# ScalarE issues the x loads from the fourth block on, and the four query weight panels are loaded later, in a fused transformer layer on 8 cores

## The chip, the cores and the metric

One Trainium2 chip, all 8 cores. Each core has five engines with an instruction queue each: TensorE (PE), VectorE (DVE), ScalarE (ACT), GpSimd (POOL) and SyncE (SP). Here SP issues transfers only, POOL issues transfers only (those that cast float32 to bfloat16), and PE, DVE and ACT compute. The cores don't exchange data; a pair of them works on one batch element, each on half of its rows. The metric is the device time in microseconds of the slowest core.

## The reference, cut to what matters

One diffusion trunk layer over x (4 x 4096 x 2048) with a context of 256 rows per batch element:

```
mod = silu(c) @ w_mod + b_mod                     # six vectors: shift, scale, gate, twice
h   = rms(x) * (1 + sc1) + sh1                    # the same for ctx, with its own vectors
proj = h @ w_in                                   # [query compression 512 | key/value 256 + 64 rotary | u | v | gates]
q   = rms(rms(qc) @ w_uq) with rotary             # 8 heads, 128 + 64 columns each
k,v = from rms(kvc) @ w_ukv, rms, rotary          # keys: 4096 latent rows and 256 context rows
attn = softmax(q k^T) v;  sgu = gelu(u) * (w_s norm(gelu(v)) + b_s)
x   = x + g1 * ((g_a * (attn @ w_a) + g_s * (sgu @ w_b)) @ w_out)
x   = x + g2 * swiglu(rms(x) * (1 + sc2) + sh2)
```

## The kernel before, in words

Each core runs these stages one after the other on PE: the first part of the modulation (to about 150 us of the trace), a stage over nine **blocks** of rows (about 165 to 752 us), the gating MLP (to about 980 us), attention (to about 2500 us), and gates, output projection and FFN. The change touches the block stage alone.

A block is 512 rows of x, or the 256 context rows. `TBS = [8, 4, 5, 6, 7, 0, 1, 2, 3]` is their order; block 8 is the context, blocks 4 to 7 are the rows of the core's partner, of which only keys and values are needed, and blocks 0 to 3 (`OWN`) are the core's own, which need queries too. `p` is a block's place in this order, so block 8 has p = 0, block 4 p = 1, block 5 p = 2, block 6 p = 3, block 7 p = 4 and block 0 p = 5.

**How a block runs.** For the block two places ahead, ACT takes the row sums of squares (`act_row`, line 1186) and DVE scales the rows into `xs` (`dve_row`, line 1452). For the block one place ahead PE transposes `xs` (`pe_tr`, line 761), and ACT and DVE write it out as `hTb`. For the block itself PE makes the key/value compression (`pe_kvm`, line 791), then runs "users": for each of the 8 heads h a key product (`k`, lines 829 and 830), and for four tiles of rows two value products each (`v`, lines 833 and 834). DVE copies each key product from PSUM to one of **three** buffers `KTs` (line 1513), ACT squares it for its norm (line 1241), SP stores the buffer to memory (line 542). DVE's copy for head h waits until the store of head h - 3 has landed. The value tiles have two buffers `Vs`, written by DVE (line 1519) and ACT (line 1247) and stored by SP (line 547). In an own block PE also makes the query compression (`pe_qc`, line 867), with the weight panels `qc` 0 and 1, and per head the query product (`pe_head`, lines 896 and 898), with the panels `uq` 0 and 1; DVE scales its two parts into two buffers each (`QNs`, `QRs`, lines 1555 and 1556), which SP stores (lines 651 and 653); the scaling for head h waits for both stores of head h - 2.

**The loads of x.** Rows come in tiles of 128 (1024 KB) in four buffers `xt`. In the code, `sp_x` waits until DVE has read the buffer's last content (`n_xs`) and issues the load on SP. SP issues the first three blocks' tiles ahead of its loop over the blocks. In its loop, in the block of place p, it issues the four tiles of place p + 3: in a block of keys and values between the stores of heads 3 to 6, in an own block (that is block 0 alone, since p + 3 < 9) ahead of all its stores. These are 24 loads, in blocks 8, 4, 5, 6, 7 and 0. They are used in the next block.

**The modulation panels.** The second part of the modulation is 64 panels (`mslot`, 512 KB each as bfloat16) in three buffers, which POOL loads (line 678) and PE multiplies between other work (`pe_panel`, line 842): 4 in block 8, 3 each in blocks 4 to 7, 12 in each own block. The load of panel i waits for the product of panel i - 3. POOL's list is in a fixed order; in it the loads of the four query weight panels `wsl` (line 682, 1024 KB each as bfloat16) stand between panels 7 and 8. They are first needed in block 0. The 4 panels `usl` of the gating MLP are issued in the same way in block 3, the last one.

Of the kernel before, what the change touches and what calls it, by code (L numbers as in the profile page):

```python
# [92 lines left out]
def build():  # L93
# [186 lines left out]
    OWN = list(range(4))  # L280
# [210 lines left out]
        return out  # L491


    def sp_x(sp, tb, a):
        i = ROW[tb, a]
        if i >= 4:
            sp.wait_ge(n_xs.s, n_xs[rows[i - 4]])
        src = ctxb[a * 128:(a + 1) * 128, :] if tb == 8 else xk[tb * 512 + a * 128: tb * 512 + (a + 1) * 128, :]
        sp.dma_start(out=xt[i % 4], in_=src).then_inc(xt_ld[i % 4].s, xt_ld[i % 4].up((tb, a)))

    def sp_cs(sp, tb):
        i = css.index(tb)
# [6 lines left out]
    def sp_prog(sp):  # L509
# [4 lines left out]
            sp.dma_start(out=dst, in_=src).then_inc(cst.s, cst.up(key))  # L514
        sp.dma_start(out=T2.rearrange("p a b -> p (a b)"), in_=bs_d).then_inc(T2_ld.s, T2_ld.up("T2"))
        for a in range(2):
            sp_x(sp, TBS[0], a)
        sp_cs(sp, TBS[1])
        for a in range(4):
            sp_x(sp, TBS[1], a)  # L520
        sp_cs(sp, TBS[2])
        for a in range(4):
            sp_x(sp, TBS[2], a)
        for p, tb in enumerate(TBS):
            tsl = slice(tb * 512, (tb + 1) * 512)
            if tb in OWN:
                sp.wait_ge(tr_ac.s, tr_ac[tb, 6])
                sp.wait_ge(tr_dv.s, tr_dv[tb, 7])
                sp.dma_start(out=hT_d[:, :, tsl].rearrange("j p t -> p j t"), in_=hT_of(tb)).then_inc(hT_st.s, hT_st.up(tb))
            if tb in OWN and p + 3 < 9:  # L530
                for a in range(4):
                    sp_x(sp, TBS[p + 3], a)
            if tb == 3:

                sp.wait_ge(tr_mm.s, tr_mm[3, 7])
                sp.wait_ge(hT_st.s, hT_st[0])
                sp.dma_start(out=hTc[0], in_=hT_d[:, :, 0:512].rearrange("j p t -> p j t")).then_inc(hTc_ld[0].s, hTc_ld[0].up(0))
            ntok = nt_(tb) * 128
            for h in range(H):
                i = HEAD[tb, h]  # L540
                sp.wait_ge(kn_cp.s, kn_cp[tb, h])
                sp.dma_start(out=KT_d[h, :, tb * 512:tb * 512 + ntok], in_=KTs[i % 3][:, 0:ntok]).then_inc(KT_st[i % 3].s, KT_st[i % 3].up((tb, h)))
                if h % 2 == 1 and h // 2 < nt_(tb):
                    a = h // 2
                    sp.wait_ge(v_lo.s, v_lo[tb, a])
                    sp.wait_ge(v_hi.s, v_hi[tb, a])
                    sp.dma_start(out=V_d[tb * 4 + a], in_=Vs[a % 2]).then_inc(V_st[a % 2].s, V_st[a % 2].up((tb, a)))
                if tb in OWN and h > 0:
                    sp_q(sp, tb, h - 1)
                if tb not in OWN and p + 3 < 9 and 3 <= h < 7:  # L550
                    sp_x(sp, TBS[p + 3], h - 3)
            if tb in OWN:
                sp_q(sp, tb, H - 1)
            if 3 <= p + 2 < 9:
                sp_cs(sp, TBS[p + 2])
# [118 lines left out]
    def wloadM(pool, i):  # L674

        if i >= ringM2.n:
            pool.wait_ge(mod_r.s, mod_r[i - ringM2.n])
        pool.dma_start(out=mslot2[i % ringM2.n], in_=w_m2[i]).then_inc(ringM2.sem(i), 16)

    def wloadW(pool, key, src):  # L680
        i = LW[key]
        pool.dma_start(out=wsl[i % ringW.n], in_=src).then_inc(ringW.sem(i), 16)
# [11 lines left out]
    def pool_prog(pool):  # L694
        for pn in range(16):
            if pn >= ringM1.n:
                pool.wait_ge(mod_w.s, mod_w[pn - ringM1.n])
            pool.dma_start(out=mslot1[pn % ringM1.n], in_=w_m1[pn]).then_inc(ringM1.sem(pn), 16)
            if pn == 7:
                pool.dma_start(out=wsTb, in_=wsT_d).then_inc(wsT_ld.s, wsT_ld.up("wsT"))  # L700
            if pn == 11:
                pool.dma_start(out=wkv, in_=w_kv.rearrange("(k p) n -> p k n", p=128)).then_inc(wkv_ld.s, wkv_ld.up("wkv"))
                pool.dma_start(out=wukv, in_=w_ukv.rearrange("(k p) n -> p k n", p=128)).then_inc(wukv_ld.s, wukv_ld.up("wukv"))
        for i in range(8):
            wloadM(pool, i)

        pool.wait_ge(mod_w.s, mod_w[15])
        for i in range(2):
            wloadW(pool, ("qc", i), w_p[i])
        for i in range(2):  # L710
            wloadW(pool, ("uq", i), w_uq[i])
        for i in range(8, 60):
            wloadM(pool, i)
        pool.wait_ge(n_xs.s, n_xs[3, 3])
        for i in range(4):
            pool.dma_start(out=usl[i], in_=w_p[2 + i]).then_inc(u_ld.s, u_ld.up(i))
        for i in range(60, 64):
            wloadM(pool, i)
        pool.wait_ge(q_mm.s, q_mm[3, H - 1])
        for i in range(4):  # L720
            wloadW(pool, ("v", i), w_p[6 + i])
        for tb in DB:
            for n in range(16):
                for q, w in enumerate(("ga", "gs", "b")):
                    wloadD(pool, (w, tb, n), w_g[n, q])
            for cb in range(4):
                for q in range(4):
                    wloadD(pool, ("o", tb, cb, q), w_o[cb, q])
            for f in range(44):
                for q, w in enumerate(("fa", "fb")):  # L730
                    wloadD(pool, (w, tb, f), w_f1[f, q])
            for cb in range(4):
                for fg in range(11):
                    wloadD(pool, ("f2", tb, cb, fg), w_f2[cb, fg])
# [536 lines left out]
    def act_block(act, tb):  # L1271
        p = TBS.index(tb)
        nxt = NXT.get(tb)
        nx2 = TBS[p + 2] if p + 2 < 9 else None
        act_kvsq(act, tb, 0)
        if nxt is not None:
            act_evict(act, nxt, 0)
        if nx2 is not None:
            act_row(act, nx2, 0)
        act_kvsq(act, tb, 1)  # L1280
        if nxt is not None:
            act_evict(act, nxt, 3)
        if nx2 is not None:
            act_row(act, nx2, 1)
        act_kvsq(act, tb, 2)
        act_kvroot(act, tb)
        if nxt is not None:
            act_evict(act, nxt, 6)
        if nx2 is not None:
            for a in range(2, nt_(nx2)):  # L1290
                act_row(act, nx2, a)
            act_root1(act, nx2)
        if tb not in OWN:
            for i in range(len(kv_users(tb))):
                act_user(act, tb, i)
            return
        for c in range(4):
            act_qcsq(act, tb, c)
        for h in range(H):
            act_user(act, tb, 2 * h)  # L1300
            act_user(act, tb, 2 * h + 1)
            if h > 0:
                act_hroot(act, tb, h - 1)
            act_hsq(act, tb, h)
        act_hroot(act, tb, H - 1)
# [621 lines left out]
```

## Time and profile before

| | |
|---|---|
| median of 3 runs | 4578.53 us (4572.96 to 4604.38) |
| the profiled execution | 4580.04 us, span of its slowest core 4578.3 us (core 0) |
| spans of the 8 cores | 4542.1 to 4578.3 us |
| PE, DVE, ACT busy, whole span | 90%, 33%, 28% |
| block stage, core 0 | 165.7 to 752 us; PE busy 407 of 586 us |
| lengths of blocks 8, 4, 5, 6, 7 | 43.2, 67.6, 43.9, 42.1, 44.9 us |
| lengths of blocks 0, 1, 2, 3 | 95.1, 75.9, 75.9, 97.7 us |

The lengths are measured on PE, from a block's first product (line 791) to the next block's. All of them are on the path that sets the end, since the stages follow each other on PE. A transfer's landing time runs from its issue to the moment when its last part has arrived. The DMA share of a stretch is the mean busy share of the core's 16 DMA engines.

### The profile page before, as it was taken

Reading aid. Unit: us, or ns where it says so; the run is one execution under the profiler, and the core shown is the slowest. Engines: PE = TensorE matmul, PEld = TensorE weight load, DVE = VectorE, ACT = ScalarE, POOL = GpSimd, SP = SyncE. Lnnn points to the kernel's source line nnn. Section 1 sums busy time; section 2 is a strip of 40 time slices with the busy share of each in tenths; the row PEclk is TensorE's granted clock in tenths of the full one; section 3 lists DMA queues with packets and bytes.
Section 4 is the critical chain, followed back from the end, with each engine's and each line's share of the span. In section 5 each row is a group of like instructions: output and inputs, shape, how many; then the busy total and the mean of one; then the engine's idle time right before and its main releaser. Section 6 shows DMA issues by size and latency. Waiting matters only on the chain.

```text
span 4578.3 us, 55602 instructions; the slowest of 8 cores (4542.1 to 4578.3 us)
## 1 busy us (share of the span) xinstructions
PE 4121.1 (90%) x20829; PEld 1914.3 (42%) x21229; DVE 1498.3 (33%) x1931; ACT 1262.5 (28%) x1576; POOL 262.2 (6%) x491
## 2 busy tenths in 40 slices
PE   1457786969999999999899999998999999999999
PEld 0223343434444444444444444443444444444444
DVE  0245542348888894112311010011112410101101
ACT  1344532229999994111200000000111210000000
POOL 1000010000000000000000000000000000000000
PEclk9868998989999999999999999999999999999999
DMA  9777887051111203344554444667434743443463
GB/s 191 164 185 209 177 182 150 20 121 56 45 32 32 63 3 109 71 81 85 158 103 74 78 79 74 152 117 191 83 71 86 175 74 74 76 81 74 88 143 87
DMA packets 204932, 470.92 MB, mean 103 GB/s; under 512 B 66592, under 2 KB 98688, under 8 KB 191616
## 3 DMA queue, kind: packets, MB, share of 16 engines
q0 software_dynamic: 72176, 271.35, 34.5%
q1 hardware_dynamic: 132496, 195.99, 13.3%
q8 instruction: 176, 2.88, 0.2%
q14 instruction: 84, 0.69, 0.1%
HBM read 664.11 MB, written 74.50 MB: 161 GB/s over the span
## 4 chain that ended last, share of the span: by engine, by line
PE 83%; DMA 6%; DVE 4%; issue 3%; ACT 2%; another core or an unknown queue 2%; DVEq 0%; SPq 0%; POOL 0%; ACTq 0%; POOLq 0%
PE pp L1133 13%; PE pp L1135 13%; PE pp L1150 13%; PE pp L1070 5%; PE pp L1023 5%; PE pp L1025 5%; PE pp L1072 5%; PE pp L1094 5%; PE pp L1046 3%; PE pp L1082 2%; PE pp L1045 2%; PE pp L976 2%; PE pp L996 2%; PE pp L1078 2%; PE pp L791 2%
## 5 line engine op out<-in xcount | busy, mean ns | idle before, releaser
L1340 ACT ACTIVATE PT<-pp,small,rk 128x1024 bf16<-128x1024 f32 x544 | 641.6, 1203 | 39.6 <-PE pp L1046 3.7
L1133 PE MATMUL pp<-hTd,dslot 128*128 128x512 bf16 x2760 | 636.6, 381 | 9.6 <-DVE hTd L1736 6.4
L1135 PE MATMUL pp<-hTd,dslot 128*128 128x512 bf16 x2756 | 632.0, 379 | 3.2
L1665 DVE TENSOR_TENSOR dacc<-dacc,PT 128x1024 f32<-128x1024 f32 x512 | 608.0, 1222 | 67.1 <-ACT PT L1340 50.1
L1150 PE MATMUL pp<-dslot,actT 128*128 128x512 bf16 x2760 | 605.2, 379 | 6.3 <-DVE actT L1745 3.4
L1745 DVE TENSOR_TENSOR actT<-pp,sg 128x512 bf16<-128x512 f32 x176 | 121.8, 692 | 1098.4 <-ACT sg L1412 1098.4
L1133 PEld LDWEIGHTS pp<-hTd,dslot 128*128 128x128 bf16 x2816 | 275.9, 98 | 340.9 <-issue 12.9
L1150 PEld LDWEIGHTS pp<-dslot,actT 128*128 128x128 bf16 x2816 | 275.4, 98 | 336.1 <-issue 4.3
L1135 PEld LDWEIGHTS pp<-hTd,dslot 128*128 128x128 bf16 x2816 | 275.6, 98 | 332.2
L1412 ACT ACTIVATE sg<-pp 128x512 bf16<-128x512 f32 x176 | 105.1, 597 | 1099.9 <-PE pp L1135 1099.9
L1023 PE MATMUL pp<-Qn,KTh 128*128 128x512 bf16 x1065 | 319.8, 380 | 23.0 <-DVE rk L1806 21.8
L1025 PE MATMUL pp<-Qr,krot 128*128 128x512 bf16 x1066 | 320.0, 380 | 1.2
L1070 PE MATMUL pp<-hTd,dslot 128*128 128x512 bf16 x1008 | 233.3, 383 | 5.0 <-DVE ats L1680 4.1
L692 POOL DMA_DIRECT2D dslot<-w_f x264 | 139.6, 533 | 1715.1 <-PE pp L1135 1150.3
L1094 PE MATMUL pp<-dslot,mgT 128*128 128x512 bf16 x1002 | 226.9, 387 | 8.4 <-DVE mgT L1694 7.3
L1072 PE MATMUL pp<-hTd,dslot 128*128 128x512 bf16 x998 | 229.8, 379 | 1.4
L1691 DVE TENSOR_TENSOR tt<-pp,sg 128x512 f32<-128x512 f32 x64 | 44.3, 692 | 549.0 <-ACT sg L1372 549.0
L1758 DVE TENSOR_TENSOR tt<-pp,gbc 128x512 f32<-128x512 f32 x64 | 43.8, 685 | 528.9 <-PE pp L1150 528.9
L1046 PE MATMUL pp<-PT,Vh 128*128 128x512 bf16 x544 | 206.1, 379 | 1.4 <-issue 0.3
L1045 PE MATMUL pp<-PT,Vh 128*128 128x512 bf16 x522 | 197.8, 379 | 9.0 <-ACT oacc L1350 6.8
L1371 ACT ACTIVATE sg<-pp 128x512 bf16<-128x512 f32 x64 | 38.2, 597 | 572.8 <-PE pp L1082 572.8
L1023 PEld LDWEIGHTS pp<-Qn,KTh 128*128 128x128 bf16 x1088 | 106.5, 98 | 155.5 <-issue 31.5
(175 smaller groups left out, 3420.8 us busy)
## 6 DMA issues: line engine op xcount, KB each, us to landing
dslot<-w_f POOLq DMA_DIRECT2D x264, 512.0 KB, 6.9
dslot<-w_g POOLq DMA_DIRECT2D x96, 512.0 KB, 7.2
xt<-xk SPq DMA_DIRECT2D x32, 1024.0 KB, 12.2
mslot<-w_m POOLq DMA_DIRECT2D x64, 512.0 KB, 8.4
mslot<-w_m POOLq DMA_DIRECT2D x16, 1024.0 KB, 56.9
xn<-xk SPq DMA_DIRECT2D x16, 1024.0 KB, 14.8
dslot<-w_o POOLq DMA_DIRECT2D x32, 512.0 KB, 9.1
xn_s<-xn SPq DMA_DIRECT2D x16, 1024.0 KB, 11.5
```

Of the source, the lines that this page charges most:

```text
L1023: pe.matmul(st[:, hf * 512:(hf + 1) * 512], lhsT=KTh[b][:, kt * 128:(kt + 1) * 128], rhs=Qn[b][:, q0 + hf * 512:q0 + (hf + 1) * 512], star ...
L1025: t = pe.matmul(st[:, hf * 512:(hf + 1) * 512], lhsT=krot[:, kt * 128:(kt + 1) * 128], rhs=Qr[b][:, q0 + hf * 512:q0 + (hf + 1) * 512], st ...
L1045: pe.matmul(po[:, 0:512], lhsT=Vh[h % 2][:, kt, :], rhs=pt[:, 0:512], start=(kt == 0), stop=(kt == NKT - 1))
L1046: pe.matmul(po[:, 512:1024], lhsT=Vh[h % 2][:, kt, :], rhs=pt[:, 512:1024], start=(kt == 0), stop=(kt == NKT - 1)).then_inc(at_o.s, at_o.u ...
L1070: pe.matmul(PB[b4], lhsT=w_ga[:, k, :], rhs=hTd[:, k, tk], start=(k == 0), stop=(k == 15))
L1072: pe.matmul(PB[b4 + 1], lhsT=w_gs[:, k, :], rhs=hTd[:, k, tk], start=(k == 0), stop=(k == 15))
L1094: t = pe.matmul(PB[i % 6], lhsT=mgT[:, n, a * 128:(a + 1) * 128], rhs=w[n // 4][:, n % 4, :], start=(n == 0), stop=(n == 15))
L1133: pe.matmul(pa, lhsT=w_a[:, k, :], rhs=hTd[:, k, tk], start=(k == 0), stop=(k == 15))
L1135: t = pe.matmul(pb, lhsT=w_b[:, k, :], rhs=hTd[:, k, tk], start=(k == 0), stop=(k == 15))
L1150: t = pe.matmul(PB[a], lhsT=actT[:, f, a * 128:(a + 1) * 128], rhs=w[:, fi, :], start=(f == 0), stop=(f == 43))
L1340: act.activation(out=PT[n % NPT], in_=PP[i % 3], func=AF.Exp, scale=rk[:, kt * H + h:kt * H + h + 1], bias=small[:, 1:2]).then_inc(at_p.s, ...
L1665: v.tensor_tensor(out=da, in0=da, in1=pt, op=ALU.add).then_inc(at_d.s, at_d.up((h, qb, kt)))
```

## The change

ACT issues the 24 loads of x of places 3 to 8, at these points of its own list: in blocks 8 and 4 to 7 after its work for users 6, 8, 10 and 12 (keys of heads 3, 4, 5, 6; in block 8, which has 12 users only, after users 6, 8, 10 and at the end), in block 0 after its squares of query compression 1, 2 and 3, and after user 0. The wait for `n_xs` goes along. SP's loop keeps the stores, and the loads of the first three blocks stay on SP. On POOL the two `qc` panels are issued behind modulation panel 10 and the two `uq` panels behind panel 13.

```diff
-    def sp_x(sp, tb, a):
+    def load_x(eng, tb, a):
         i = ROW[tb, a]
         if i >= 4:
-            sp.wait_ge(n_xs.s, n_xs[rows[i - 4]])
+            eng.wait_ge(n_xs.s, n_xs[rows[i - 4]])
...
-        sp.dma_start(out=xt[i % 4], in_=src).then_inc(xt_ld[i % 4].s, xt_ld[i % 4].up((tb, a)))
+        eng.dma_start(out=xt[i % 4], in_=src).then_inc(xt_ld[i % 4].s, xt_ld[i % 4].up((tb, a)))
...
-            if tb in OWN and p + 3 < 9:
-                for a in range(4):
-                    sp_x(sp, TBS[p + 3], a)
...
-                if tb not in OWN and p + 3 < 9 and 3 <= h < 7:
-                    sp_x(sp, TBS[p + 3], h - 3)
...
-        for i in range(2):
-            wloadW(pool, ("qc", i), w_p[i])
-        for i in range(2):
-            wloadW(pool, ("uq", i), w_uq[i])
         for i in range(8, 60):
             wloadM(pool, i)
+            if i == 10:
+                for c in range(2):
+                    wloadW(pool, ("qc", c), w_p[c])
+            if i == 13:
+                for c in range(2):
+                    wloadW(pool, ("uq", c), w_uq[c])
...
         if tb not in OWN:
-            for i in range(len(kv_users(tb))):
+            n = len(kv_users(tb))
+            for i in range(n):
                 act_user(act, tb, i)
+                if nx3 is not None and i >= 6 and i % 2 == 0 and i < 14:
+                    load_x(act, nx3, i // 2 - 3)
+            if nx3 is not None and n < 14:
+                load_x(act, nx3, 3)
             return
         for c in range(4):
             act_qcsq(act, tb, c)
+            if nx3 is not None and c > 0:
+                load_x(act, nx3, c - 1)
         for h in range(H):
             act_user(act, tb, 2 * h)
+            if nx3 is not None and h == 0:
+                load_x(act, nx3, 3)
```

## Rows read from the trace of the kernel before

**Rows 1.** The page: its head, and two DMA queues (packets, MB, share of 16 engines).
```profile
span 4578.3 us, 55602 instructions; the slowest of 8 cores (4542.1 to 4578.3 us)
q0 software_dynamic: 72176, 271.35, 34.5%
q1 hardware_dynamic: 132496, 195.99, 13.3%
```

**Rows 2.** Busy time by block: us, engines, granted clock, DMA share, GB/s.
```profile
165.70:208.90 43.20, 22.23 (x233) 16.07 (x236) 15.76 (x29) 18.09 (x31) 2.13 (x4) 0.73 0.77 170
208.90:276.50 67.60, 32.04 (x254) 16.14 (x256) 21.82 (x32) 22.13 (x33) 3.70 (x7) 0.65 0.82 172
276.50:320.40 43.90, 32.06 (x256) 16.13 (x261) 21.84 (x34) 22.13 (x33) 1.59 (x3) 0.77 0.67 184
320.40:362.50 42.10, 31.21 (x256) 15.87 (x259) 21.64 (x33) 22.13 (x33) 1.59 (x3) 0.78 0.68 198
362.50:407.40 44.90, 31.50 (x256) 15.96 (x259) 21.64 (x33) 22.13 (x33) 1.60 (x3) 0.77 0.68 197
407.40:502.50 95.10, 73.09 (x573) 36.96 (x582) 46.19 (x70) 42.87 (x71) 7.87 (x12) 0.88 0.82 200
502.50:578.40 75.90, 62.20 (x545) 32.70 (x552) 45.77 (x71) 42.23 (x70) 7.87 (x12) 0.98 0.81 170
...
654.30:752.00 97.70, 60.71 (x473) 29.18 (x481) 35.76 (x56) 29.61 (x53) 8.99 (x17) 0.86 0.90 183
```

**Rows 3.** POOL in order of time: loads around block 4 and block 5.
```profile
227.02 1.07 POOL L682 DMA_DIRECT2D wsl<-w_p  x2
...
294.64 0.54 POOL L678 DMA_DIRECT2D mslot<-w_m  x1 [64.44 <-PE pp L842]
```

**Rows 4.** Waits in block 4: total, times, longest us.
```profile
DVE KTs L1513 <- DMA KT_s<-KTs: 22.8, 5, 7.4
```

**Rows 5.** The chain that ended last, 165 to 500 us: start, us, what.
```profile
233.01 18.80 DMA KT_s<-KTs
...
299.85 8.13 DMA KT_s<-KTs
310.90 6.91 DMA KT_s<-KTs
...
396.24 8.58 DMA KT_s<-KTs
...
451.77 20.71 DMA QTr_s<-QRs
```

**Rows 6.** The same busy view for the users' part of blocks 5 and 6.
```profile
294.60:320.40 25.80, 14.63 (x108) 6.06 (x108) 17.02 (x24) 10.94 (x18) 1.59 (x3) 0.70 0.81 189
338.50:362.50 24.00, 13.75 (x108) 5.88 (x108) 17.02 (x24) 10.93 (x18) 1.59 (x3) 0.72 0.84 211
```

**Rows 7.** DVE in order of time: start, us, and in brackets the idle before.
```profile
207.09 0.42 DVE L1513 CAST KTs<-pp 128x256 bf16<-128x256 f32 x1 [4.88 <-DMA KT_s<-KTs]
...
317.91 0.69 DVE L1513 CAST KTs<-pp 128x512 bf16<-128x512 f32 x1 [2.19 <-DMA KT_s<-KTs]
...
404.91 0.69 DVE L1513 CAST KTs<-pp 128x512 bf16<-128x512 f32 x1 [3.87 <-DMA KT_s<-KTs]
...
464.55 0.69 DVE L1513 CAST KTs<-pp 128x512 bf16<-128x512 f32 x1 [3.73 <-DMA KT_s<-KTs]
...
472.64 0.75 DVE L1555 SCALAR_TENSOR_TENSOR QNs<-pp,small,rqb 128x512 bf16<-128x512 f32 x1 [6.81 <-DMA QTr_s<-QRs]
```

**Rows 8.** DMA queues in the trace between 431 and 446 us (block 0).
```profile
q0 software_dynamic: 334, 1.24, 50.6%
q1 hardware_dynamic: 309, 2.29, 48.9%
```

**Rows 9.** Waits in block 0: total, times, longest us.
```profile
PE pp L842 <- DMA mslot<-w_m: 4.8, 3, 3.1
```

**Rows 10.** SP's x loads of the whole run: ns to issue, min/median/max, first and last start.
```profile
L499 SPq DMA_DIRECT2D xt<-xk x32: 327/386/5702, 27.6 to 442.5; - x32
```

**Rows 11.** ACT in order of time in block 7: start, us, idle before.
```profile
398.43 0.60 ACT L1241 ACTIVATE sq<-pp 128x512 bf16<-128x512 f32 x1 [1.79 <-DVE KTs L1513]
```

More of the change, by code:

```diff
@@ L516, in sp_prog @@
         for a in range(2):
-            sp_x(sp, TBS[0], a)
+            load_x(sp, TBS[0], a)
         sp_cs(sp, TBS[1])
         for a in range(4):
-            sp_x(sp, TBS[1], a)
+            load_x(sp, TBS[1], a)
         sp_cs(sp, TBS[2])
         for a in range(4):
-            sp_x(sp, TBS[2], a)
+            load_x(sp, TBS[2], a)
         for p, tb in enumerate(TBS):
@@ L1274, in act_block @@
         nx2 = TBS[p + 2] if p + 2 < 9 else None
+        nx3 = TBS[p + 3] if p + 3 < 9 else None
         act_kvsq(act, tb, 0)
```

## The prediction

> **What bounds the kernel now.** I began with the page's head and its split of the transfers by queue [rows 1], and took from it what a megabyte costs. The software queue (POOL's loads, counted in bfloat16 bytes) moved 271.35 MB in 34.5% of 4578.3 us: 5.8 us of all 16 engines for each MB, so 6.1 us for a weight panel of 1024 KB and 24.4 us for four. The hardware queue took 13.3% for 195.99 MB: 3.1 us for each MB, 3.3 us for a tile of x.
>
> Then the busy view, cut at the blocks [rows 2]. The reader should compare blocks with the same work. Blocks 4 to 7 do the same; three take 43.9, 42.1 and 44.9 us (mean 43.6) and block 4 takes 67.6, 24.0 more, at the highest DMA share of the four. PE, DVE and ACT are busy for the same time in all four. POOL's list says what is different: the four query panels are issued at 227 us, in block 4 [rows 3]. That 24.0 us of extra length stands beside 24.4 us of DMA time for four panels says that they came nearly unhidden. Block 3, where four panels are loaded too, agrees: 97.7 against block 1's 75.9 us, 21.8 more. Block 0 is 19.2 us longer than block 1 with no big panel; it carries x loads, block 1 doesn't.
>
> Third, what waits. In block 4 DVE stood 22.8 us for stores of keys [rows 4], and the chain of waits [rows 5] runs through key stores in every block up to 7 (two in each) and through a query store of 20.71 us in block 0. So this stage hangs on how long a small store takes to land: three buffers, and the copy of head h needs the store of head h - 3. Landing is 18.80 us in the chain of block 4, 6.9 to 8.6 in blocks 5 and 7.
>
> **The panels (POOL).** Block 4 loses all four: -24.0 us, down to the mean of its like. Cover lost or gained there: none, the three modulation panels stay. The `qc` pair now goes out behind panel 10, which POOL issued at 294.64 us [rows 3], the start of the users' part of block 5; the `uq` pair in the same place of block 6. Neither is needed before block 0, so no wait for them appears. What they queue up is the modulation panels behind them in POOL's order (11 and 12, then 14 and 15), needed a block later; those in block 4 waited behind four panels without stopping block 5, so I cost this at nothing.
>
> What they cost in blocks 5 and 6 no row shows. Lower end: 0, if the DMA engines' idle time of the whole block takes them (0.33 of 43.9 us is 14.5, more than the pair's 12.2). Upper end: half of 24.0, 12.0 each. I take the work less what is idle in the users' part, where stores are waited for: 0.19 of 25.8 us is 4.9 and 0.16 of 24.0 is 3.8 [rows 6], so +7.3 and +8.4, together +15.7 (between 0 and 24.0). The idle time before that part can't be used, since the pair is issued only then. **Sum for the panels: -24.0 + 15.7 = -8.3 us.**
>
> **The x loads (ACT instead of SP).** Today a key store is behind tiles of x in SP's queue. In blocks 8, 4, 5, 6 and 7 this matters for head 4's store, issued right behind the first tile: head 7's copy waits for it, and DVE stands idle for 4.88 us in block 8, 2.19 in block 5 and 3.87 in block 7 [rows 7]. With the tiles in another queue the store no longer queues behind 3.3 us of tile, but it shares the engines with them. How it is shared can be read where two queues are both full: 334 packets of one against 309 of the other [rows 8], so they take turns packet by packet, and each packet of a store waits for one of a tile. The gain lies between 0 and the whole idle; I take half: 2.4 in block 8, 1.9 in block 7, 1.9 in block 4 (like block 7, since its panels are gone). In blocks 5 and 6 I take 0, as the panels now fill them. That is -6.2.
>
> Block 0 is the large one. There SP issues four tiles, 13 us of transfer, ahead of all stores, and they alternate with POOL's panels at one to one, so all stores behind them land some 20 us late: DVE waits 3.73 us for a key store and 6.81 for a query store, 10.5 together [rows 7]. After the change these stores take turns with the tiles. What is late next is the modulation panel, for which PE already waits up to 3.1 us there [rows 9], because the DMA engines are full. I give 3.1 back: **-7.4 us** (between 0 and -10.5).
>
> SP loses 24 loads and their waits on `n_xs`; it had nothing else to do, so that is worth 0 of itself. ACT gets both. Each wait on `n_xs` is for a DVE row scaling that stands in DVE's list ahead of the copy for which ACT's previous instruction already waited, so it adds none. Behind each load stand ACT's copy of the value half and the next square, for which PE's next users wait. SP's issues have a median of 386 ns [rows 10]; 24 make 9.3 us on ACT. ACT stands idle 1.79 us just after one of these places [rows 11], which hides it. Between 0 and 9.3, nearest to hidden: +1.0.
>
> At this point a rule speaks against the change. The Trainium skill (DMA: Bandwidth & Descriptors, Issuing engines are not separate DMA queues) says that transfers issued by several engines run on the same 16 DMA engines and interleave, and that spreading them saves sequencer time only. By it the two gains of this part would be 0. The same page (Queues, rings and completion order) says that SP and ACT have a ring each on every DMA engine, taken in turn; by that the late stores do come forward. The turns of [rows 8] speak for the second, though between POOL's and SP's queues only.
>
> **Sum:** -8.3 - 6.2 - 7.4 + 1.0 = -20.9 us. The profiled execution took 4580.04 us, so 4559; it lies 1.5 us above the median of the three runs, so against that median **4558 us**. Everything behind the stage follows on PE and moves as a whole. The other cores have the same program, and I take their gain as equal.
>
> **The rivals.**
>
> *The panels' cost only moves.* Four panels cost 24.0 for 24.4 us of work, a slope near one from the first byte, so two would cost 12.0 each and the panels' sum is 0. For it: that slope, and stores already waited for in blocks 5 and 6 [rows 5, 7]. Against: idle DMA in [rows 6]. Total -20.9 + 8.3 = -12.6: 4566 us.
>
> *The queue makes no difference.* ACT's loads land in the same turn as SP's stores (the profile counts one hardware queue [rows 1]), or share so evenly that stores land as late as before. Then only the panels' part is left, -8.3 + 1.0 = -7.3: 4571 us. Chance 0.17, with the skill's first rule among its reasons.
>
> *All of it hides.* The pairs cost 0, and every idle named goes whole: 4.88, 3.87 three times for blocks 4, 7 and (as a bound) one of 5 and 6, 2.19 for the other, 10.5 in block 0. That is -24.0 - 29.2 = -53 at the end; the middle of this case is about -37: 4541 us.
>
> *ACT is held by its loads (slower than before).* SP's issue took up to 5.7 us when transfers stood in its queue [rows 10]. On ACT this would hold back the squares and value copies that PE waits for. With 1.8 us of idle behind each [rows 11], an issue of 5.7 us costs 24 x 3.9 = 94 us, and with the gains the kernel is at +73: 4652 us. It decides from 24 x (d - 1.8) = 21, an issue of 2.7 us. Against it: ACT has at most four tiles outstanding, one for each buffer, and the median is 0.39 us.
>
> **How the numbers follow.** Forecast 0.42, panels only move 0.22, queue makes no difference 0.17, all hides 0.12, ACT held 0.07. The range of 8 in 10 reaches from 4536, which takes in the middle of the good case, to 4586, which takes in the two weak ones with the spread of the runs (4573 to 4579 for two of them); left out are the far end of the good case and the held ACT. One per cent, 46 us, is about what a measurement can tell from no change. Faster by more needs nearly the whole of the good case: 0.04. Slower by more needs issues of 4.6 us and over (24 x (d - 1.8) - 21 = 46): 0.04. Within: 0.92.
>
> **What would show it.** Right: block 4 near 42 us; blocks 5 and 6 near 51; block 0 near 88 with no query-store wait over 4 us; key stores of head 4 landing in about 5 us in blocks 8 and 7; x issues on ACT under 0.7 us. Wrong: blocks 5 and 6 at 56 (first rival) or 44 (all hides); block 0 still at 95 with stores landing in 20 us (queue makes no difference); idle on PE behind ACT's squares with long issues before them (ACT held); or PE waiting for modulation panels by more than 5 us in a block, which would mean that a third queue starves POOL's.

## The result: slightly slower, and the profile after

The changed kernel took 4592.57 us (median of 20 runs) beside 4579.54 us (20 runs of the kernel before in the same session); the ratio is 1.0027, 95% interval 1.0016 to 1.0039, so it is 12 us slower. The forecast was 4558 us. Both kernels have some executions in which one die has a lower clock and the time is some per cent longer; the ratio, and every time and ratio from here on, leaves those out.

The profiled execution took 4594.0 us. The page of the changed kernel, its head and its three large queues (packets, MB, share of 16 engines):

```profile
span 4592.2 us, 55602 instructions; the slowest of 8 cores (4553.9 to 4592.2 us)
...
q0 software_dynamic: 72176, 271.35, 34.9%
q1 hardware_dynamic: 129040, 170.83, 11.7%
q10 hardware_dynamic: 3456, 25.17, 1.7%
```

Against [rows 1] the instructions and the megabytes are the same. What is new is the queue `q10`: the 24 tiles that ACT issues have left `q1` and have one of their own.

The block stage of core 0, in the busy view by block (us, then PE, PEld, DVE, ACT, POOL, granted clock, DMA share, GB/s), in the order 8, 4, 5, 6, 7, 0, 1, then 3:

```profile
167.50:215.20 47.70, 21.46 (x234) 15.93 (x237) 15.76 (x29) 18.10 (x31) 2.12 (x4) 0.64 0.79 197
215.20:264.70 49.50, 31.51 (x254) 16.01 (x256) 21.45 (x32) 22.27 (x33) 1.59 (x3) 0.74 0.60 149
264.70:322.00 57.30, 31.65 (x254) 15.97 (x258) 21.93 (x33) 22.28 (x33) 2.65 (x5) 0.68 0.74 173
322.00:380.60 58.60, 31.89 (x254) 16.12 (x258) 21.93 (x33) 22.39 (x33) 2.65 (x5) 0.67 0.74 175
380.60:426.40 45.80, 30.41 (x254) 15.54 (x258) 21.64 (x33) 22.31 (x33) 1.60 (x3) 0.80 0.66 184
426.40:522.90 96.50, 73.26 (x572) 36.96 (x583) 46.20 (x71) 42.45 (x71) 7.87 (x12) 0.88 0.80 194
522.90:599.10 76.20, 62.50 (x548) 32.90 (x555) 45.77 (x71) 42.53 (x71) 7.86 (x12) 0.98 0.83 168
...
675.00:771.00 96.00, 60.19 (x477) 29.05 (x485) 36.95 (x58) 29.62 (x53) 9.00 (x17) 0.88 0.97 190
```

Laid against [rows 2]: block 8 +4.5, block 4 -18.1, block 5 +13.4, block 6 +16.5, block 7 +0.9, block 0 +1.4, block 3 -1.7. Busy times of PE, DVE and ACT agree within 1.2 us in each block; all of the difference is waiting. (In [rows 2] the cuts at 502.5 and behind it, and here those at 522.9 and behind it, stand at a block's second compression product. Cut at the first, as the text on them says, block 0 is 89.7 us before and 90.4 after, and block 1 76.9 before: block 0 was 12.8 us longer than block 1, not 19.2.) The first product of the gating MLP comes at 767.2 instead of 748.0 us, 19.2 later, of which 1.8 were there when the stage began. The span of core 0 grew by 13.9 only. By the mean over the 8 cores the MLP starts 16.2 us later and the last instruction ends 16.4 later, so nothing came back behind the stage.

The views are of core 0, and one core is a rough measure. The two cores of a pair (0 and 1, 2 and 3, and so on) end 14 to 32 us apart in the changed kernel's 13 executions, and which of the two is later changes from one to the next. Where it matters, the mean over the 8 cores of the same trace is given too.

Which stores set these lengths is in the chain of waits of the changed kernel (start, us, what):

```profile
201.33 11.92 DMA KT_s<-KTs
...
250.66 11.91 DMA KT_s<-KTs
291.01 25.27 DMA KT_s<-KTs
348.69 26.24 DMA KT_s<-KTs
...
471.80 20.58 DMA QTr_s<-QRs
499.52 10.43 DMA QTr_s<-QRs
```

Before, [rows 5] had 18.80 us in block 4 and 20.71 in block 0; the same chain has one more there:

```profile
252.67 21.71 DMA KT_s<-KTs
```

The two long ones of block 4 have become 9.42 and 11.91; now there are two of over 25, in blocks 5 and 6 where the panels went, the one in block 0 has stayed, and a second has come behind it.

### The profile page after: what moved, and what is told of

Its sections match the earlier page's. It is cut to its first block, busy times and chain, and to the rows that moved or that the text cites. A ratio compares the mean times of both kernels' runs of the same rounds, so it can differ in the third digit from the quotient of the medians.

```text
span 4592.2 us, 55602 instructions; the slowest of 8 cores (4553.9 to 4592.2 us)
## 1 busy us (share of the span) xinstructions
PE 4118.0 (90%) x20829; PEld 1913.5 (42%) x21229; DVE 1498.7 (33%) x1931; ACT 1263.2 (28%) x1576; POOL 262.2 (6%) x491
## 3 DMA queue, kind: packets, MB, share of 16 engines
q10 hardware_dynamic: 3456, 25.17, 1.7%
## 4 chain that ended last, share of the span: by engine, by line
PE 83%; DMA 6%; DVE 3%; issue 3%; ACT 2%; another core or an unknown queue 2%; DVEq 0%; ACTq 0%; POOL 0%; SPq 0%; POOLq 0%
PE pp L1131 13%; PE pp L1133 13%; PE pp L1148 13%; PE pp L1021 5%; PE pp L1023 5%; PE pp L1068 5%; PE pp L1070 5%; PE pp L1092 5%; PE pp L1044 3%; PE pp L1043 3%; DMA KT_s<-KTs 2%; PE pp L1080 2%; PE pp L974 2%; PE pp L994 2%; PE pp L1076 2%
## 5 line engine op out<-in xcount | busy, mean ns | idle before, releaser
L1021 PE MATMUL pp<-Qn,KTh 128*128 128x512 bf16 x1065 | 319.8, 380 | 22.1 <-DVE rk L1814 20.9
L1766 DVE TENSOR_TENSOR tt<-pp,gbc 128x512 f32<-128x512 f32 x64 | 43.9, 685 | 528.9 <-PE pp L1148 528.9
```

The costliest lines, as they stand in the source:

```text
L1021: pe.matmul(st[:, hf * 512:(hf + 1) * 512], lhsT=KTh[b][:, kt * 128:(kt + 1) * 128], rhs=Qn[b][:, q0 + hf * 512:q0 + (hf + 1) * 512], star ...
```

## The experiments

Twelve runs, timed against the kernel before. **Turns** is the theory with which I began: a store that is waited for shares the 16 DMA engines with whatever other queue is busy, and pays for it whether the other transfer was issued ahead of it or behind it. Its rivals came with the experiments. The lengths are those of core 0, measured as in the table of the time before; "MLP" is the start of the first product of the gating MLP there, "mean" the same as the mean over the 8 cores.

| kernel | ratio, 95% | 8 | 4 | 5 | 6 | 7 | MLP | mean |
|---|---|---|---|---|---|---|---|---|
| before | 1 | 43.2 | 67.6 | 43.9 | 42.1 | 44.9 | 748.0 | 734.9 |
| the change | 1.0027, 1.0016 to 1.0039 | 47.7 | 49.5 | 57.3 | 58.6 | 45.8 | 767.2 | 751.1 |
| e1 / e10, x on ACT | 1.0041, 1.0027 to 1.0056 / 1.0038, 1.0021 to 1.0055 | 46.0 | 76.9 | 44.5 | 44.4 | 44.6 | 764.2 | 757.8 |
| e2, panels moved | 0.9996, 0.9984 to 1.0007 | 42.2 | 42.9 | 55.0 | 53.6 | 41.3 | 743.4 | 731.4 |
| e3, panels in gaps | 0.9951, 0.9936 to 0.9966 | 41.3 | 43.3 | 42.2 | 42.6 | 43.7 | 723.2 | 719.3 |
| e6, all panels in gaps | 0.9942, 0.992 to 0.9963 | 39.2 | 43.4 | 42.4 | 42.5 | 43.3 | 696.1 | 703.4 |
| e11, tile ahead of V | 1.0002, 0.9989 to 1.0015 | 40.0 | 68.9 | 41.6 | 43.4 | 41.9 | 744.2 | 739.2 |
| e12, x on ACT late | 0.9963, 0.9942 to 0.9984 | 37.2 | 69.6 | 39.6 | 37.7 | 37.8 | 729.7 | 724.5 |
| e4, x behind stores | 0.9948, 0.9929 to 0.9966 | 38.0 | 64.0 | 41.5 | 37.6 | 37.5 | 721.3 | 714.1 |
| e9, the same on ACT | 0.996, 0.9917 to 1.0003 | 37.0 | 64.4 | 42.1 | 39.0 | 39.6 | 733.5 | 725.2 |
| e5, e3 and e4 | 0.9914, 0.9867 to 0.996 | 37.2 | 41.6 | 43.8 | 42.7 | 41.9 | 709.3 | 709.5 |
| e7, e5 and e6 | 0.9914, 0.9872 to 0.9955 | 36.7 | 42.3 | 44.7 | 44.0 | 41.4 | 692.6 | 693.3 |

(The lengths of the line e1 / e10 are from e10. The traces of e7 and e9 are of their longest executions here, 4575.8 and 4596.9 us; core 0 took 4530.5 and 4557.7 in them. e8 has no ratio and stands in its own section.)

### The two halves: e1, e10 and e2

e1 and e10 are the same kernel: the change with the old lines for the panels on POOL, so against the changed kernel

```diff
+        for i in range(2):
+            wloadW(pool, ("qc", i), w_p[i])
+        for i in range(2):
+            wloadW(pool, ("uq", i), w_uq[i])
         for i in range(8, 60):
             wloadM(pool, i)
-            if i == 10:
...
```

e2 is the kernel before with the new lines for the panels, and SP's loads of x as they were:

```diff
-        for i in range(2):
-            wloadW(pool, ("qc", i), w_p[i])
-        for i in range(2):
-            wloadW(pool, ("uq", i), w_uq[i])
         for i in range(8, 60):
             wloadM(pool, i)
+            if i == 10:
+                for c in range(2):
+                    wloadW(pool, ("qc", c), w_p[c])
...
```

> The x loads on ACT as in the change, the four query panels in block 4 as before. Theory 'turns': stores and tiles of x now take turns packet by packet, and the value store and head 4's key store both pay for it, where before only one tile stood ahead of head 4's store. Block 8 then takes about 47.7 us (43.2 before), block 7 about 46, block 0 about 96, and block 4, where POOL's queue is full too, 3 to 8 us more than its 67.6. In all +8 to +15 us: the x loads are most of the +12.6 of the change. Rival 'panels': the separate queue is worth the 13 us that were forecast and the moved panels cost 25; then this run is 13 us below the kernel before. Rival 'work only moves': 0 within 3 us.

> The same kernel as e1_x_on_act, run again for a profile that can be laid beside the one of before. If stores that take turns with the x tiles are the cost: block 4 at 46 to 48 us against 43.2 before (V1's and head 4's stores both late), blocks 8 and 7 a few us longer than before, block 6 65 to 72 (its panels stand where they stood), and the first v product of the SGU stage 15 to 20 us later than before; the time 12 to 20 us over the kernel before. If the move of the queue did nothing by itself, block lengths within 1 us of before in blocks 4 to 7.

> The query panels behind modulation panels 10 and 13 as in the change, the x loads on SP as before. 'Turns': block 4 falls to 44 and blocks 5 and 6 rise by about 12 each, as each packet of a panel holds up a packet of a store wherever stores are under way: 0 within 4 us in all. 'Panels': +25 us. The step of the prediction (idle DMA time of the users' part takes some of the work): -8 us, blocks 5 and 6 near 51.

In the expectation of e10 two block names are slips: 43.2 us before is block 8, not block 4, and the panels stand in block 4, not block 6. Read so, block 8 came out at 46.0, block 4 at 76.9 and the rest within 2.3 us of before.

e1 took 4594.8 to 4597.7 us, 19 us over the kernel before, e10 4593.0 to 4595.7, 17 over. e2 took 4571.0 to 4577.8, some 2 under, which its interval doesn't tell from nothing. So the x loads on ACT cost 17 to 19 us, the moved panels give next to nothing, and the sum is near the 12 of the change. By the mean over the 8 cores the blocks 8, 4, 5, 6 and 7 of e10 are longer by 5.0, 5.5, 2.6, 2.9 and 3.2 us. The panels of e2, by the busy view of its blocks 5 and 6:

```profile
252.90:307.90 55.00, 32.77 (x254) 16.28 (x258) 21.91 (x33) 22.13 (x33) 2.65 (x5) 0.69 0.79 191
307.90:361.50 53.60, 32.56 (x254) 16.25 (x258) 21.93 (x34) 22.13 (x33) 2.65 (x5) 0.70 0.78 196
```

Block 4 gave 24.7 us (67.6 to 42.9), and blocks 5 and 6 took 11.1 and 11.5 of it back. The cores don't agree here. Cores 0, 2, 5 and 7, the later of each pair in this trace, paid 11 to 13 us in each of the two blocks, the other four 5 to 9. The means are -23.2, +9.6 and +9.1. The later cores set the time.

### Where the panels cost nothing: e3

```diff
-        for i in range(8):
+        for i in range(7):
             wloadM(pool, i)
...
-        for i in range(2):
-            wloadW(pool, ("qc", i), w_p[i])
-        for i in range(2):
-            wloadW(pool, ("uq", i), w_uq[i])
-        for i in range(8, 60):
+        panels = [(7, 4, ("qc", 0), w_p[0]), (10, 5, ("qc", 1), w_p[1]),
+                  (13, 6, ("uq", 0), w_uq[0]), (16, 7, ("uq", 1), w_uq[1])]
+        for i in range(7, 60):
+            for at, blk, key, src in panels:
+                if i == at:
+                    pool.wait_ge(kv_mm.s, kv_mm[blk, 1])
+                    wloadW(pool, key, src)
             wloadM(pool, i)
```

One panel goes out in each of blocks 4 to 7, while PE makes the compression and no store is under way.

> The kernel before, with one query panel in each of blocks 4, 5, 6 and 7, issued when PE has finished the second key/value product (line 791, about 10 us into a block), ahead of the block's modulation panels. That is the stretch of about 8 us in which the DMA engines are idle and no store is under way. 'Turns': a panel there has no store to hold up, so block 4 falls to 44 and the others stay within 2 us: -18 to -24 us. 'Work only moves' (the stage is bound by DMA work, wherever it is put): 0 to -8 us.

It took 4550.8 to 4558.2 us, 22 less than before by the ratio. The transfers of e3 between 294 and 342 us (issue, count, KB of each, median us to landing):

```profile
KT_s<-KTs SPq DMA_DIRECT2D x9, 128.0 KB, 7.1
wsl<-w_uq POOLq DMA_DIRECT2D x1, 1024.0 KB, 10.0
```

The panel needs 10.0 us, and the key stores of the same block land in 7.1 us, as in a block without one (7.6 in block 5 of the kernel before; 10.7 in block 5 of e2, with a pair). Blocks 4 to 7 are 43.3, 42.2, 42.6 and 43.7 us, so on core 0 24.4 us of DMA work has gone in without a trace; by the mean over the cores blocks 5 to 7 are 0.8 to 1.5 us longer than before. The idle time of the engines was there, in the part of the block that the change's place doesn't reach. e3 differs from e2 in two things, though: the place, and one panel in a block instead of two. No run has a single panel among the stores, so what the place alone is worth is not shown.

### What the queue does, and what the order: e11, e12, e4, e9

In e1 two things are new at once: the tiles have a queue of their own, and each is issued a little earlier than on SP (tile 0 ahead of the value store, not behind it). e11 has the order alone, on one queue:

```diff
+                if tb not in OWN and p + 3 < 9 and 3 <= h < 7:
+                    sp_x(sp, TBS[p + 3], h - 3)
                 if h % 2 == 1 and h // 2 < nt_(tb):
                     a = h // 2
...
-                if tb not in OWN and p + 3 < 9 and 3 <= h < 7:
-                    sp_x(sp, TBS[p + 3], h - 3)
```

> The kernel before, with everything on SP's queue, but each tile of x issued one place earlier, ahead of the value store that follows the same head's key store: the order of issue that the changed kernel has, without its second queue. If a queue of its own is what costs (the tiles take turns with the stores), this is near the kernel before: 4574 to 4584, ratio 0.999 to 1.002, and head 7's copy in block 8 waits 4 to 6.5 us. If the order of issue alone is what costs, it is at the time of e1: 4588 to 4598, ratio 1.002 to 1.005, with a wait of 8 to 10 us there.

e12 has the queue, with the tiles later. It is e1 with this in the blocks without queries:

```diff
-                if nx3 is not None and i >= 6 and i % 2 == 0 and i < 14:
-                    load_x(act, nx3, i // 2 - 3)
-            if nx3 is not None and n < 14:
-                load_x(act, nx3, 3)
+                if nx3 is not None:
+                    for a, at in enumerate((10, 12, 14, 15) if n == 16 else (9, 10, 11, 11)):
+                        if at == i:
+                            load_x(act, nx3, a)
```

> e1_x_on_act (x on ACT's queue, panels where they were), but in the blocks without queries the first tile goes out with head 5's key store instead of head 3's, so that the stores of value row 1 and of head 4, for which head 7 and the value copies wait, have no tile beside them. If turns between a tile and an awaited store are the cost: 4560 to 4578, ratio 0.996 to 1.0, and head 7's copy in block 8 waits under 3 us. If a queue on ACT costs wherever its tiles stand: 4586 to 4600, ratio above 1.002. Block 0 is as in e1 and keeps its 90 to 95 us by both.

e11 took 4575.4 to 4583.1 us, the time of before; e12 4560.5 to 4562.4, 16 less than before and 32 less than e10, from the same loads in the same queue. The transfers of core 0 from 195 us to head 7's copy in block 8 show how (issue, count, KB of each, median us to landing). The kernel before:

```profile
xt<-xk SPq DMA_DIRECT2D x4, 1024.0 KB, 11.2
KT_s<-KTs SPq DMA_DIRECT2D x5, 64.0 KB, 9.4
V_s<-Vs SPq DMA_DIRECT2D x1, 256.0 KB, 2.4
```

e11, the same stretch:

```profile
xt<-xk SPq DMA_DIRECT2D x4, 1024.0 KB, 8.4
KT_s<-KTs SPq DMA_DIRECT2D x5, 64.0 KB, 7.1
V_s<-Vs SPq DMA_DIRECT2D x1, 256.0 KB, 6.3
```

e10, with head 7's copy from DVE's list in order of time (in brackets the idle time before it):

```profile
KT_s<-KTs SPq DMA_DIRECT2D x5, 64.0 KB, 11.9
V_s<-Vs SPq DMA_DIRECT2D x1, 256.0 KB, 9.8
...
212.06 0.42 DVE L1519 CAST KTs<-pp 128x256 bf16<-128x256 f32 x1 [10.37 <-DMA KT_s<-KTs]
```

And e12:

```profile
xt<-xk ACTq DMA_DIRECT2D x4, 1024.0 KB, 11.4
KT_s<-KTs SPq DMA_DIRECT2D x5, 64.0 KB, 2.1
V_s<-Vs SPq DMA_DIRECT2D x1, 256.0 KB, 2.1
```

The kernel before has its copy in [rows 7], with 4.88 us of idle. In one queue a value store behind a tile takes 6.3 us (e11), ahead of it 2.4 (before). In two queues, with the tiles issued in step with the stores, it takes 9.8, the key stores 11.9, and head 7 waits 10.37 us instead of 4.88 (e10). Issued behind the awaited stores, in the same second queue, the stores take 2.1 us, and no wait of head 7 is left (e12). All cores agree. Head 4's key store in block 8, from issue to landing, takes as the mean over the 8 cores 6.4 us before and 6.2 in e11, 10.6 in the changed kernel, 11.3 in e10, 1.9 in e12 and 1.7 in e4. So neither ACT's queue nor the order of issue by itself costs anything. What costs is an awaited store that has tiles of another queue beside it. The changed kernel itself, from 195 to 215 us, shows the same (its queues in that stretch, then as above):

```profile
q10 hardware_dynamic: 432, 3.15, 49.7%
q1 hardware_dynamic: 1388, 1.02, 15.8%
...
xt<-xk ACTq DMA_DIRECT2D x4, 1024.0 KB, 8.6
KT_s<-KTs SPq DMA_DIRECT2D x5, 64.0 KB, 11.4
V_s<-Vs SPq DMA_DIRECT2D x1, 256.0 KB, 8.6
...
213.35 0.42 DVE L1521 CAST KTs<-pp 128x256 bf16<-128x256 f32 x1 [9.18 <-DMA KT_s<-KTs]
```

SP's own transfers took 15.8% of the engines' time in 20 us, 3.2 us of work, and landed in 8.6 to 11.4 us. Two stretches of it show how they came to be late. ACT issued tile 0 at 199.75 us, SP the value store at 200.92 and head 4's key store at 201.33. From 201.5 to 205 us there is one queue at work:

```profile
q10 hardware_dynamic: 102, 0.84, 88.2%
```

So the second queue did not take the store past the tile that had been issued 1.2 us before it. From 207 to 212 us both queues are at work:

```profile
q10 hardware_dynamic: 187, 1.40, 89.9%
q1 hardware_dynamic: 186, 0.14, 8.3%
```

The turns are one to one, and the tile's packets of 8 KB take 89.9% of the time, the stores' small ones 8.3.

e4 goes to the end of that line: SP issues all four tiles of a block behind the block's last key store. e9 is the same with ACT as the issuer.

```diff
-            if tb in OWN and p + 3 < 9:
-                for a in range(4):
-                    sp_x(sp, TBS[p + 3], a)
...
-                if tb not in OWN and p + 3 < 9 and 3 <= h < 7:
-                    sp_x(sp, TBS[p + 3], h - 3)
+            if p + 3 < 9:
+                for a in range(4):
+                    sp_x(sp, TBS[p + 3], a)
```

> The kernel before, but SP issues the four tiles of x behind the last key store of each block instead of between the stores of heads 3 to 6 (and in block 0 instead of ahead of all stores). The panels stay in block 4. 'Turns': no tile stands ahead of or beside a store, so the waits before head 7's copy (4.88, 2.19, 3.87 us in blocks 8, 5 and 7) go, and in block 0 most of the 10.5 us: -12 to -22 us, block 0 near 85. Against: tiles come late for ACT's row sums in the next block, then waits for x appear there and the gain is lost, 0 or more.

> As e1, but ACT issues all four tiles at the end of its list for a block, behind its work for the last head. 'Turns': tiles on a queue of their own do no harm when no store is under way, so this is e4 on another queue: -18 to -28 us against the kernel before, within 5 us of e4. If the queue itself or the issues on ACT were the cost, it would stay above e4 by more than 10 us.

e4 took 4552.4 and 4554.2 us, 24 less than before. Of e9's runs five lie at 4553.2 to 4556.8 and two at 4580.8 and 4596.9; the five agree with e4, the interval includes 1. Block 0, cut in each of these traces at the first compression product of block 1 (some 5 us earlier than in the table of before), is 76.2 us in e4 and 77.4 in e9, 89.7 before. In e12, whose block 0 is as in the change, it is 89.9. Part is given back in block 1, which by the same cut goes from 76.9 us to 82.7 in e4 and 87.2 in e9. There the tiles come late: ACT waits for a tile of x once, for 6.5 us, in e4, and three times, 6.2 us in all, in e9, a wait that the kernel before doesn't have in block 1.

### Shorter packets: e8

e8 is e1 with each tile as four transfers of 512 columns: 13824 packets in `q10` for the same 25.17 MB, 2 KB a row instead of 8.

```diff
+            for c in range(4):
+                eng.dma_start(out=xt[i % 4][:, c * 512:(c + 1) * 512], in_=src[:, c * 512:(c + 1) * 512]).then_inc(xt_ld[i % 4].s, 16)
```

> As e1 (x loads on ACT, panels in block 4), but each tile is loaded by four transfers of 512 columns, so a packet of x holds 2 KB instead of 8. Same bytes, same queue, four times the issues on ACT (1.3 us a tile). 'Turns': what a store pays is the length of the other queue's packet at each turn; with packets a quarter as long the stores of blocks 8 and 7 land 2 to 3 us sooner, block 8 is back at 43 to 45 us, and the run is 5 to 15 us below e1. 'Shared by bytes': stores land as in e1, and the time is that of e1 or up to 10 us more for ACT's issues.

One of its timed runs can be compared, 4591.3 us, so there is no ratio. From 195 to 210 us on its core 0:

```profile
V_s<-Vs SPq DMA_DIRECT2D x1, 256.0 KB, 6.1
KT_s<-KTs SPq DMA_DIRECT2D x4, 64.0 KB, 6.7
```

Key stores there land in 6.7 us instead of 11.9, as turns by the packet would have it, and block 8 is 39.8 us. On core 3 they still take 9.2 (e10 there: 11.5), block 8 is 45.4 us, and the slowest core sets the time. By the mean over the 8 cores head 4's store of block 8 lands in 7.9 us instead of 11.3, block 8 is 42.6 us instead of 45.0, and the MLP starts at 751.8 instead of 757.8. Shorter packets make the stores land sooner; what the kernel gains by them is not shown by one run.

### Putting the gains together: e5, e6 and e7

e5 is e3 and e4 together. e6 is e3 with the four `usl` panels spread too (one each in blocks 2 and 3, two behind the last query product), and e7 is e6 and e4:

```diff
+            if i == 43:
+                pool.wait_ge(n_xs.s, n_xs[3, 3])
+                pool.wait_ge(kv_mm.s, kv_mm[2, 1])
+                uload(pool, 0)
+            if i == 55:
+                pool.wait_ge(kv_mm.s, kv_mm[3, 1])
+                uload(pool, 1)
...
-        pool.wait_ge(n_xs.s, n_xs[3, 3])
-        for i in range(4):
-            pool.dma_start(out=usl[i], in_=w_p[2 + i]).then_inc(u_ld.s, u_ld.up(i))
...
+        for i in (2, 3):
+            uload(pool, i)
```

> Both moves that helped: one query panel in the gap of each of blocks 4 to 7, and SP's tiles of x behind the stores of each block. Alone they gave -22 and -24 us. 'Turns': they take different waits away, so they add up, less what they now share: the tiles move into the same gap as the panel (13 us of tiles and 7 of panel in some 18 us), and the end of the panel meets the modulation panels and the first stores. -35 to -44 us. 'Work only moves': one of the two gains goes, -22 to -28.

> e3_panels_in_gaps with the SGU weight panels spread as in e7_all_spread (one in the gap of block 2, one in that of block 3, two after the last query product), and the x loads left where they are in the kernel before. If e7's gain over e5 was the last block's freed stores (17 us) less 10 us of new waits in the SGU stage, the same here: last block 12 to 17 us shorter than in e3 and 3 to 8 us of time, so 4544 to 4551, ratio 0.993 to 0.9945. If the gain needs the x tiles behind the stores as well, no gain over e3: 4554, ratio 0.995.

> As e5, and of the four panels of the gating MLP, all issued in block 3 before (21.8 us by the lengths of blocks 1 and 3), one goes into the gap of block 2, one into the gap of block 3, and two behind the last query product of block 3, ahead of the four panels of the second half; PE waits for them in two pairs. 'Turns': block 3 falls from 97.7 to about 78, and a wait of up to 5 us may show at the third pair's first product: 12 to 20 us below e5, so -47 to -62 us in all.

e5 took 4540.3 to 4549.8 us (three of four under 4542), about 37 less than before, of the 46 of its two parts. With the tiles behind the stores a panel in the same gap is no longer free: by the mean over the cores blocks 5, 6 and 7 are 3.4, 5.6 and 4.0 us longer in e5 than in e4. e6 took 4549.8 to 4554.6. Against e3 its gating MLP starts 27 us earlier on core 0 and 15.9 earlier by the mean over the cores, the last block being 81.4 us instead of 98.3; yet the spans are 4 us shorter by that mean. e7 took 4532.1 to 4542.1 in five runs and 4575.8 in a sixth: 41 us under the kernel before in the typical run, and the fastest version here. Its MLP starts 16.7 us ahead of e5's (16.2 by the mean) and the kernel ends some 5 ahead. In e7 this is where part of the gain went, by the waits between 690 and 800 us (total, times, longest):

```profile
PE pp L1005 <- DMA wsl<-w_p: 7.4, 2, 3.9
PE pp L985 <- DMA usl<-w_p: 2.4, 1, 2.4
```

The MLP's panels have become late: 9.8 us, a wait that e5 doesn't have. e6 has 8.1 us of it.

## Why the prediction was wrong

**The sum.** Forecast -20.9; measured +12 by the ratio and +14.0 on the profiled executions. The range ended at 4586, 6.6 below the median. Most of the miss is the part on the x loads: forecast -6.2 - 7.4 + 1.0 = -12.6, measured +17 to +19 by e10 and e1. The part on the panels, forecast -8.3, measured -2 by e2, with an interval from -7 to +3. None of the rivals had a queue on ACT making the stores later than they were.

**Panels, gain of block 4 (-24.0): right.** e2 has -24.7 (-23.2 by the mean); in the change it shows as -18.1, because the x loads take 6.6 of it there.

**Panels, cost in blocks 5 and 6 (+7.3, +8.4): the term that was mis-sized.** On core 0 e2 measured +11.1 and +11.5, close to the full work of a pair (12.2), and on all four later cores 11 to 13, so where the time is set the rival "the panels' cost only moves" was nearly right. By the mean over the cores it is +9.6 and +9.1, between the two. The step that failed is the credit of 4.9 and 3.8 us for idle DMA time in the users' part. A reason, argued and not tested by itself: that idle time lies between a store and the next, where PE, DVE and SP wait for one another, so that a panel doesn't only fill it but makes the stores later that end it (key stores of block 5 land in 10.7 us in e2, 7.6 before). e3 has the same four panels for nearly nothing, one in a block, in idle time during which nobody waits for a store. In the change, the pair and the tiles are in two further queues beside the stores, and blocks 5 and 6 rise by 13.4 and 16.5, with landings of 25.27 and 26.24 us; with x on SP (e2) the same two were 21.71 and 20.71.

**x loads in blocks 8, 7 and 4 (-6.2): wrong in sign.** I had written that a key store "no longer queues behind 3.3 us of tile" but takes turns with it, and took half of the wait as gain. The failed step is to put the worst case at zero: a gain "between 0 and the whole idle". By the mean over the cores e10 has +19.2 us in blocks 8 and 4 to 7. The step left out that on SP's queue an awaited store had to share with none of the tiles but those issued before it. The value store was ahead of tile 0 (2.4 us to land; then 8.6), and only one tile was ahead of head 4's store. On a queue of its own a tile that is issued before the store still stands ahead of it, and one that is issued after it takes turns with it all the same. Measured: head 7's wait in block 8 went from 4.88 to 9.18 us, block 8 +4.5. The forecast of 5 us for head 4's store was 11.92 in the chain (7.44 before).

**Block 0 (-7.4): wrong; it is +1.4 (-1.0 by the mean over the cores).** Stores there landed as late as before. The stretch from 426 to 523 us of the changed kernel:

```profile
DVE QNs L1563 <- DMA QTr_s<-QRs: 16.7, 3, 11.0
...
PE pp L840 <- DMA mslot<-w_m: 5.7, 3, 3.7
```

The query stores cost DVE 16.7 us (12.7 in block 0 before), and PE waits 5.7 for modulation panels (4.8 in [rows 9]). The four tiles stand beside the first stores instead of ahead of them, and POOL's panels are a third party; that this is why nothing was gained is argued from e10 and e12, which leave block 0 at 90.1 and 89.9 us by the first product. That the loss itself is real and larger than I took it to be (10.5) is shown by e4 and e9: 12 to 14 us come off block 0 once the tiles are behind the stores, whoever issues them (6 to 10 of them come back in block 1).

**ACT's issues (+1.0): right, 0 or near it.** All x loads of ACT in the changed kernel (ns min/median/max, first and last start):

```profile
L500 ACTq DMA_DIRECT2D xt<-xk x24: 334/334/390, 199.8 to 464.4; - x24
```

ACT in order of time around the first of them:

```profile
199.68 0.38 ACT L1239 ACTIVATE sq<-pp 128x256 bf16<-128x256 f32 x1 [7.46 <-DVE KTs L1521]
199.75 0.39 ACTq L500 DMA_DIRECT2D xt<-xk  x1
200.25 0.60 ACT L1245 ACTIVATE Vs<-pp 128x512 bf16<-128x512 f32 x1 [0.18 <-issue]
```

None took over 0.39 us, and 0.18 us of idle follows. The rival "ACT held by its loads" had the sign right and the mechanism wrong: its price hung on issues of 2.7 us and more. Its 5.7 us was misread too: [rows 10] is of the whole run, and that issue lies at 33 us, ahead of the block stage. In the stage no x load of SP took over 0.69 us.

**The rule that spoke against the change.** By the runs, the transfers of ACT and SP share the DMA engines and interleave (187 against 186 packets), and SP's issue time, which ACT's queue saved, was worth nothing. The Trainium skill (DMA: Bandwidth & Descriptors, Issuing engines are not separate DMA queues) says that transfers of several issuing engines interleave on the same DMA engines and that only sequencer time is saved, and the runs agree. I had set it against the round robin of the rings and drawn a gain from the second. Round robin is as much a cost: it lets the tile forward too. The same page of the Trainium skill (Queues, rings and completion order) puts the switch between queues at packets, each typically of 9 to 17 descriptors. What the profile counts as a packet is one row, of which each engine has nine in a transfer (144 over 16). Turns of one row and turns of nine would give the same equal counts, and e8 shortens both, so the runs don't tell which it is.

What stays open: why the two cores of a pair end 14 to 32 us apart, why some cores paid half for the panels in e2, what a single panel among the stores would cost, and where the rest of e6's earlier start went (15.9 us at the MLP, 4 at the end against e3; 8.1 of it is the wait for the MLP's panels on core 0).

## What to carry to other kernels

In this kernel a second DMA queue didn't protect a small store from a large load; it took away the order that had protected it. Before moving a load, list the transfers that someone waits for, and issue the load behind the last of them: that gave 24 us here from SP and 16 from ACT (18 in e9, with an interval that includes no change). A megabyte panel, one in a block and in a stretch without stores, cost next to nothing; in pairs beside stores it cost 5.7 us on core 0 and 4.7 by the mean over the cores. Don't count idle DMA time as free where it lies between small awaited transfers.

## What the runs showed of the hardware

- **A small store has as many packets as a large load.** 3456 packets for 24 tiles are 144 for 1024 KB. A stretch of e4, 199.8 to 202.6 us, holds a value store and two key stores (256 + 2 x 64 KB, 0.39 MB), with 11 packets of others:

```profile
q1 hardware_dynamic: 443, 0.40, 40.8%
```

  That is 144 for each store, whatever its size. The Trainium skill (DMA: Bandwidth & Descriptors, The descriptor swizzle) counts, for a transfer of 1 MiB to 128 partitions by the software path, 9 read and 9 write descriptors on each of 16 engines; 9 on 16 engines is 144 as well. With turns of one to one, as between 207 and 212 us of the changed kernel (187 against 186) and in [rows 8], a store of 64 KB gives way as often as one of 1024 KB would.
- **Undisturbed, the same stores are fast.** The kernel e4, from 195 to 209 us:

```profile
KT_s<-KTs SPq DMA_DIRECT2D x5, 64.0 KB, 1.6
V_s<-Vs SPq DMA_DIRECT2D x1, 256.0 KB, 2.0
```

  So 1.6 us alone, 7.1 (e11) to 9.4 (before) with tiles in the same queue, 11.9 (e10) with tiles in another.
- **ACT's spaced issues stay short, issues in a row don't**: in the changed kernel ACT's 24 issues took 334 ns in the median and 390 at most. In e9, where ACT issues four tiles in a row, one took 1.8 us, as one of SP's did in e4.
